# Order of the work where one query tile ends and the next begins, in a hybrid attention layer

## The diff under test

In the last main step of a tile TensorE now does the pieces of that step ahead of the products instead of behind them. VectorE's multiplication by near factors is split into one call per half x. In the first step behind a tile VectorE first moves out the pieces finished in the step before, multiplies half 0, waits for the products, copies the three accumulator banks, and multiplies half 1; before, it copied first, then multiplied both halves, then moved the pieces out. All other steps keep their order.

```diff
--- before.py
+++ after.py
@@ -1186,7 +1186,7 @@
                     st = steps[n]
                     if n + 1 < N:
                         logits(n + 1)
-                    ahead = st.first or st.kind == 'loc'
+                    ahead = st.first or st.last or st.kind == 'loc'
                     if not ahead:
                         products(n)
                     for u, part in filler[n]:
@@ -1310,38 +1310,37 @@
                         after_self()
                         dve.bn_aggr(out=mv[:, r * 2:r * 2 + 2], in_=bnst[:]).then_inc(S['ln'], 1)
 
-            def near_blocks(n):
+            def near_block(n, x):
+
                 st = steps[n]
+                if not st.mult[x]:
+                    return
+                W.wait_ge('xa' if x == 0 else 'xb', n + 1)
                 if st.kind == 'loc':
                     W.wait_ge('ew', 8)
                     c = st.c
-                    for x in range(2):
-                        W.wait_ge('xa' if x == 0 else 'xb', n + 1)
-                        qb, places, width, strip = st.slots[x]
-                        c0, w = 0, width
-                        if st.p == 1 and st.t == 3 and qb == 3:
-                            at = dap(PT[n % 2], x * 1024, [[2048, 128], [512, 2], [1, 128]])
-                            dve.tensor_tensor(out=at, in0=at, in1=dap(EXW, 1024 + 2 * c * 128, [[2048, 128], [128, 2], [1, 128]]), op=ALU.mult)
-                            c0, w, strip = 128, 256, 128
-                        elif st.p == 1 and st.t == 0 and qb == 0:
-                            at = dap(PT[n % 2], x * 1024 + 256, [[2048, 128], [512, 2], [1, 128]])
-                            dve.tensor_tensor(out=at, in0=at, in1=dap(EXW, 2 * c * 128, [[2048, 128], [128, 2], [1, 128]]), op=ALU.mult)
-                            w = 256
-                        at = dap(PT[n % 2], x * 1024 + c0, [[2048, 128], [512, 2], [1, w]])
-                        dve.tensor_tensor(out=at, in0=at, in1=dap(EW, 2 * c * 384 + strip, [[3072, 128], [384, 2], [1, w]]),
-                                          op=ALU.mult).then_inc(S['nm'], 1)
+                    qb, places, width, strip = st.slots[x]
+                    c0, w = 0, width
+                    if st.p == 1 and st.t == 3 and qb == 3:
+                        at = dap(PT[n % 2], x * 1024, [[2048, 128], [512, 2], [1, 128]])
+                        dve.tensor_tensor(out=at, in0=at, in1=dap(EXW, 1024 + 2 * c * 128, [[2048, 128], [128, 2], [1, 128]]), op=ALU.mult)
+                        c0, w, strip = 128, 256, 128
+                    elif st.p == 1 and st.t == 0 and qb == 0:
+                        at = dap(PT[n % 2], x * 1024 + 256, [[2048, 128], [512, 2], [1, 128]])
+                        dve.tensor_tensor(out=at, in0=at, in1=dap(EXW, 2 * c * 128, [[2048, 128], [128, 2], [1, 128]]), op=ALU.mult)
+                        w = 256
+                    at = dap(PT[n % 2], x * 1024 + c0, [[2048, 128], [512, 2], [1, w]])
+                    dve.tensor_tensor(out=at, in0=at, in1=dap(EW, 2 * c * 384 + strip, [[3072, 128], [384, 2], [1, w]]),
+                                      op=ALU.mult).then_inc(S['nm'], 1)
                     return
-                both = [(s, near_of(st.p, st.t, 2 * st.g + s)) for s in range(2)]
-                both = [(s, r) for s, r in both if r is not None]
-                for s, (strip, sc_, q0, w) in both:
-                    W.wait_ge('xa' if s == 0 else 'xb', n + 1)
-                    if strip in ('L', 'R'):
-                        W.wait_ge('eb', 2 * st.ph)
-                        t, o, pitch = EB[st.ph % 2], sc_ + (0 if strip == 'L' else 384), 768
-                    else:
-                        t, o, pitch = EX, sc_ + (0 if strip == 'XL' else 128), 256
-                    at = dap(PT[n % 2], s * 1024 + q0, [[2048, 128], [512, 2], [1, w]])
-                    dve.tensor_tensor(out=at, in0=at, in1=dap(t, o, [[pitch, 128], [0, 2], [1, w]]), op=ALU.mult).then_inc(S['nm'], 1)
+                strip, sc_, q0, w = near_of(st.p, st.t, 2 * st.g + x)
+                if strip in ('L', 'R'):
+                    W.wait_ge('eb', 2 * st.ph)
+                    t, o, pitch = EB[st.ph % 2], sc_ + (0 if strip == 'L' else 384), 768
+                else:
+                    t, o, pitch = EX, sc_ + (0 if strip == 'XL' else 128), 256
+                at = dap(PT[n % 2], x * 1024 + q0, [[2048, 128], [512, 2], [1, w]])
+                dve.tensor_tensor(out=at, in0=at, in1=dap(t, o, [[pitch, 128], [0, 2], [1, w]]), op=ALU.mult).then_inc(S['nm'], 1)
 
             def local_norm(n):
 
@@ -1363,16 +1362,23 @@
                 norm = T.norm_at.get(n)
                 if norm is not None and norm[1] == 0:
                     gi = norm[0]
+                    for u in T.done_at[n - 1]:
+                        evacuate(u)
+                    if n < N:
+                        near_block(n, 0)
                     W.wait_ge('pv', T.last_step[gi] + 1)
                     for bank in range(3):
-                        w = 390 if bank < 2 else 260
-                        w -= 1
+                        w = 389 if bank < 2 else 259
                         dve.tensor_copy(out=OA[:, bank * 390:bank * 390 + w], in_=psB[:, bank * 512:bank * 512 + w]).then_inc(S['ae'], 1)
-                if n < N and steps[n].near:
-                    near_blocks(n)
-                if n > 0:
-                    for u in T.done_at[n - 1]:
-                        evacuate(u)
+                    if n < N:
+                        near_block(n, 1)
+                else:
+                    if n < N:
+                        near_block(n, 0)
+                        near_block(n, 1)
+                    if n > 0:
+                        for u in T.done_at[n - 1]:
+                            evacuate(u)
                 if 0 < n <= N and steps[n - 1].kind == 'loc':
                     local_norm(n - 1)
                 if norm is not None:
```

## The computation

```python
def window_gqa(q, k, v, sink, rel_bias):            # 8 heads of 64, 2 KV heads, window of 128 keys to each side
    ...
    logits = jnp.where(valid[None, :, None, None], logits + bias[None, None], NEG_INF)
    s = sink.reshape(HKV_A, G_A)[None, None, :, :, None, None].astype(jnp.float32)
    m = jnp.maximum(jnp.max(logits, -1, keepdims=True), s)
    e = jnp.exp(logits - m)
    p = e / (jnp.sum(e, -1, keepdims=True) + jnp.exp(s - m))
    o = jnp.einsum('bnhgqk,bnkhd->bnqhgd', p.astype(v.dtype), vw)
...
def diff_attention(q, k, v, lq1, lk1, lq2, lk2, subln_w, rel_bias, lambda_init):   # 4 heads, all keys
    ...
        bias = table[t5_bucket(kpos[None, :] - qpos[:, None])].transpose(2, 0, 1)
        logits = jnp.einsum('bqhmd,bkhmd->bhmqk', qb, kh).astype(jnp.float32) * (HEAD_DIM ** -0.5)
        p = jax.nn.softmax(logits + bias[None, :, None], axis=-1)
        w = p[:, :, 0] - lam * p[:, :, 1]
        return jnp.einsum('bhqk,bkhe->bqhe', w.astype(vh.dtype), vh)
    ...
    o = rms_norm(o, subln_w) * (1.0 - lambda_init)
...
def hybrid_layer(x, c, w_in, w_out, w_ada, b_ada, ln_g, ln_b, sink,
                 lq1, lk1, lq2, lk2, subln_w, rel_bias, lambda_init):
    mod = jax.nn.silu(c) @ w_ada + b_ada
    shift, scale, gate = jnp.split(mod, 3, axis=-1)
    u = x * (1.0 + scale[:, None]) + shift[:, None]
    proj = u @ w_in
    qa, ka, va, ga, qb, kb, vb, gb = jnp.split(proj, SPLIT_OFFSETS, axis=-1)
    oa = window_gqa(qa, ka, va, sink, rel_bias) * jax.nn.silu(ga)
    ob = diff_attention(qb, kb, vb, lq1, lk1, lq2, lk2, subln_w, rel_bias, lambda_init) * jax.nn.silu(gb)
    h = jnp.concatenate([oa, ob], axis=-1) @ w_out
    return layer_norm(ALPHA * x + gate[:, None] * h, ln_g, ln_b)
```

## The kernel as it stood

| what | value |
|---|---|
| time, median of 3 (lowest to highest) | 3174.37 us (3108.12 to 3430.23) |
| the profiled execution: its time, its span | 3101.57 us, 3099.9 us |
| spans of the 8 cores | 3095.0 to 3099.9 us |
| mean granted TensorE clock | 0.980 |
| TensorE matmuls busy | 2792.2 us (90%) |
| ScalarE busy | 2382.8 us (77%) |
| VectorE busy | 1259.7 us (41%) |
| chain that ended last | PE 72%, ACT 11%, issue 9%, DVE 4%, DMA 4% |

### Profiler output for the unedited kernel

How to read it: one execution, slowest core, us unless ns; L and a number is a source line. 1 busy time by engine, 2 the same in 40 slices (tenths; PEclk the granted TensorE clock), 3 DMA queues, 4 the chain that set the end, 5 groups by cost and what they waited for, 6 DMA issues and landing times.

```text
span 3099.9 us, 77282 instructions; the slowest of 8 cores (3095.0 to 3099.9 us)
## 1 busy us (share of the span) xinstructions
PE 2792.2 (90%) x30327; PEld 1762.9 (57%) x30672; DVE 1259.7 (41%) x2378; ACT 2382.8 (77%) x2407; POOL 288.0 (9%) x336
## 2 busy tenths in 40 slices
PE   6689898989989999889999999999999999899984
PEld 1555655656555556556655666655666555565552
DVE  0224535344453534544445443255222443243444
ACT  1378887877878888778877888877888888868882
POOL 3010010000110001110011010111000000020011
PEclk9889999999999999999999999999999999999998
DMA  9664233214242322423244242435332131132212
GB/s 235 139 145 100 80 91 89 61 49 113 58 123 61 89 66 58 120 99 122 100 130 140 112 127 95 141 124 145 113 114 52 64 98 69 73 139 71 71 71 90
DMA packets 119799, 312.70 MB, mean 101 GB/s; under 512 B 42772, under 2 KB 68756, under 8 KB 97944
## 3 DMA queue, kind: packets, MB, share of 16 engines
q1 hardware_dynamic: 69656, 268.93, 24.7%
q0 software_dynamic: 49792, 38.81, 9.8%
HBM read 283.58 MB, written 62.92 MB: 112 GB/s over the span
## 4 chain that ended last, share of the span: by engine, by line
PE 72%; ACT 11%; issue 9%; DVE 4%; DMA 4%; SPq 0%; POOL 0%; ACTq 0%; DVEq 0%; POOLq 0%
PE ps_psB L1107 26%; PE ps_psA L1070 16%; PE ps_psC L1141 9%; ACT sb_PT L1227 6%; PE ps_psC L1150 6%; PE ps_psC L697 5%; PE ps_psC L1178 5%; ACT sb_PT L1225 3%; DMA sb_XC<-xp 1%; PE ps_psB L1093 1%; ACT sb_PT L1215 1%; DMA sb_WX<-w_in 1%; DVE sb_PT L1331 1%; DMA sb_WA<-w_ada 1%; DMA utp<-sb_WA 1%
## 5 line engine op out<-in xcount | busy, mean ns | idle before, releaser
L1107 PE MATMUL ps_psB<-sb_VA,sb_PT 128*128 128x129 bf16 x16384 | 1110.2, 221 | 2.0 <-DVE sb_PT L1344 2.0
L1107 PEld LDWEIGHTS ps_psB<-sb_VA,sb_PT 128*128 128x128 bf16 x16384 | 936.2, 98 | 281.5 <-issue 273.0
L1225 ACT ACTIVATE sb_PT<-ps_psA,sb_cfar 128x1024 bf16<-128x1024 f32 x640 | 712.9, 1114 | 251.5 <-PE ps_psA L1070 249.3
L1070 PE MATMUL ps_psA<-sb_QT,sb_KT 64*128 64x512 bf16 x4096 | 706.0, 383 | 112.0 <-ACT sb_PT L1227 94.2
L1227 ACT ACTIVATE sb_PT<-ps_psA,sb_cfar 128x1024 bf16<-128x1024 f32 x640 | 710.8, 1111 | 0.0
L1225 ACT ACTIVATE sb_PT<-ps_psA,sb_farS 128x1024 bf16<-128x1024 f32 x384 | 427.9, 1114 | 155.8 <-PE ps_psA L1070 155.5
L1070 PEld LDWEIGHTS ps_psA<-sb_QT,sb_KT 64*128 64x128 bf16 x4096 | 202.1, 93 | 549.2 <-issue 487.7
L1227 ACT ACTIVATE sb_PT<-ps_psA,sb_farS 128x1024 bf16<-128x1024 f32 x384 | 426.0, 1109 | 0.0
L1150 PE MATMUL ps_psC<-sb_UR,sb_WX 128*128 128x512 bf16 x791 | 200.4, 377 | 29.7 <-DMA sb_WX<-w_in 12.0
L1178 PE MATMUL ps_psC<-sb_WX,sb_OTL 128*128 128x512 bf16 x694 | 179.3, 381 | 21.2 <-DMA sb_OTL<-ot 8.9
L1141 PE MATMUL ps_psC<-sb_UR,sb_Wqg 128*128 128x512 bf16 x660 | 178.9, 389 | 19.5 <-DVE sb_QT L1272 9.5
(11 more groups left out here) (126 smaller groups left out, 2052.9 us busy)
## 6 DMA issues: line engine op xcount, KB each, us to landing
sb_UR<-uts SPq DMA_DIRECT2D x89, 1024.0 KB, 4.9
sb_UR<-utp SPq DMA_DIRECT2D x46, 1024.0 KB, 5.1
sb_XBF<-xs POOLq DMA_DIRECT2D x16, 1024.0 KB, 13.5
uts<-sb_UR SPq DMA_DIRECT2D x16, 1024.0 KB, 8.8
sb_ZA<-xp SPq DMA_DIRECT2D x32, 512.0 KB, 5.7
yp<-sb_ZA SPq DMA_DIRECT2D x32, 512.0 KB, 2.7
sb_WA<-w_ada SPq DMA_DIRECT2D x8, 1536.0 KB, 16.4
ot<-sb_OS SPq DMA_DIRECT2D x96, 128.0 KB, 1.7
```

Source lines behind the costliest of these rows:

```text
L1070: ins = pe.matmul(out=psA[:, x * 1024 + m * 512:x * 1024 + (m + 1) * 512], lhsT=KT[m * 64:(m + 1) * 64, pos * 128:(pos + 1) * 128], rhs=QT ...
L1107: ins = pe.matmul(out=psB[:, o:o + 129], lhsT=PT[n % 2][:, c0:c0 + 128], rhs=VA[:, pos * 130:pos * 130 + 129], start=(st.first and x == 0 ...
L1225: act.activation(out=PT[n % 2][:, 0:1024], in_=psA[:, 0:1024], func=AF.Exp, bias=bias).then_inc(S['xa'], 1)
```

## A guess before measuring

The prediction took TensorE, busy 90% of the span, as the bound. It summed about 3.6 us at 12 local starts and less than 1 us elsewhere to some 4 us of 3100, forecasting no change: 3112 us likeliest, range 3090 to 3190.

## Measured

The kernel now needs 0.57% less time.

The changed kernel took 3095.91 us (median of 6 runs, 3094.72 to 3188.63) beside 3119.61 us (6 runs) for the kernel before: ratio 0.9943, 95% interval 0.9917 to 0.997, so a little faster. Some executions are slowed on a whole die, whatever the kernel, and the ratios leave them out; those of the kernel before that were kept took 3108 to 3128 us here, but 3104 us in the median in each of the two later comparisons. The profiled executions differ by 6 us (table). So the gain lies somewhere between 6 us and the 18 us of this ratio.

The account below looks back on a forecast made before the run.

Parts of the forecast that it names:

- Step 1: Tile's last step: nearly always has no piece to move ahead of the products, so TensorE's order hardly changes.
- Step 2: Tile ends without near factors in the next step: the three copies come as before, 1.37 us, ending before products need them.
- Step 3: 12 tiles beginning with local steps: first factor fills VectorE's idle time; step's end moves some 0.3 us, not 1.28.
- Step 4: Whole kernel: 12 x 0.3 us, about 3.6, plus less than 1 us from five other starts: some 4 us of 3100.
- the cap: Local starts: all waits of local products for factors, 17.8 us in 15 waits, limit the gain.
- Step 5: Whole kernel: no change, likeliest 3112 us, from 3090 to 3190; chance of staying within 2% 0.94.

## Review

### Why the prediction was right in its verdict and short in its sum

**Main cause.** The kernel became faster mostly because TensorE's clock no longer falls behind most of the local starts, the 12 places where a tile of queries ends and the local steps of the windowed attention follow. Before, the products of the first local step waited for both VectorE's copies of the accumulators and the near factors, in one gap of 1.28 us (1.06 to 1.42 us at ten of the twelve), and at 57 of 96 starts (12 on each of 8 cores) the granted clock then stood at 0.50 for about 3.4 us. With the first factor ahead of the copies, half of the local products run inside the gap, its longest piece is 0.92 us, and drops stand at 15 of 96. Two experiments show it. With VectorE's new order kept, but all local products made to wait for the second factor, the time went back to that of the kernel before (ratios 1.001 and 0.9996 in two runs), with drops at 60 of 96. With VectorE's old order kept and the gap filled with 16 matmuls whose results nobody uses, no drop was left in the 10 us behind a start, and the ten tiles behind local starts whose lengths can be compared became 6.75 us shorter. The whole change made them 10.4 us shorter (694.35 to 683.93).

**What a drop costs.** In the tile behind the third local start (copies at about 622 us) of the kernel before the distance to the next copies is 56.26 us on a core without a drop and 57.67 and 57.72 us on two with one: 1.4 us. Over all ten comparable tiles the fill saved 6.75 us for 6.4 drops per core, 1.1 us each. Two of the filled tiles had a drop 12 to 14 us behind the start, which takes 0.8 us off the fill's gain; whether part of the rest of a drop's cost falls into waits that come anyway is not shown.

**Step 1, the matmul piece moved ahead of the products in a tile's last step would change nothing, since that step has none: right.** TensorE's instructions stand in the same order in both kernels, and with all of the change but the local starts the ratio was 1.001 (0.9993 to 1.0028).

**Step 2, tile ends followed by ordinary main steps stay as they are: right.** From the products of one step to those of the next over such an end it is 3.63 us in both, and an undisturbed tile takes, for instance, 44.3 us in both. Where VectorE's order differed ahead of main steps, the copies moved by 0.3 to 0.4 us, and the next tile gave all or most of it back.

**Step 3, the local products end some 0.3 us sooner at each of 12 starts, not 1.28: right where there is a gap.** They ended 0.28 us sooner (3.71 us behind the start of the last products in place of 3.99). At the third local start, without a drop, the next tile's copies come 56.26 us behind before and 55.79 after; 0.2 us of these 0.47 is only that the copies now start later, behind the first factor (the tile ahead of them grew from 40.65 to 40.85 us), and 0.27 is gain. But at two of the 12 starts TensorE waited for only 0.38 and 0.16 us ahead of these products, so there was less to win there.

**Step 4, the sum of about 4 us: too small, and this is the step that failed.** The forecast was 12 times the 0.3 us that the products gain, less than 1 us from other starts, and no term for the clock. Measured were 6 us at least, up to 18. For the ten tiles it can be shown: 10.4 us shorter, 1.9 us given back in the other tiles, mostly because the copies start later, net 8.5. The shortest length of each of the ten on any core, which has no drop in it, fell by 4.0 us in all, so that the direct gain is about 2 us net. The other 6.5 us go with the 5.1 drops fewer per core, about 1.3 us each. The clock was readable before the forecast: in the kernel before, core 2, it was 0.91 from 1053.50 to 1057.00 us, at a local start, and 1.00 from 1011.00 to 1014.50, at a plain tile end. The waits of local products for factors, 17.8 us in all, were taken as the cap; they fell by only 3.5 us, to 14.3, while the time fell by more, because a wait is priced there without the slower matmuls behind it.

**Step 5, within 2% and within 3090 to 3190 us: right.** 3095.91 us; the likeliest 3112 us stood 16 us too high. A range of 100 us would have held with the clock or without it, so it says nothing for the sum.

The Trainium skill, in TensorE: Matmul & The Clock Gate, Part 1: The HAM clock gate, says that activity lifts a throttle between two rates, 1.2 and 2.4 GHz, and that the point of change varies from run to run. The trace agrees: the recorded clock of the kernel before and of the changed one is either 0.50 or 1.00, and the same instructions met between 5 and 9 drops at 12 local starts, depending on the core.

What stays open: the ratio of the first comparison, 0.9943, is larger than what the traces account for (6 us between median core spans), and its runs of the kernel before were slower than those of later comparisons. The spans also differ by less than the 8.5 us of the tiles: the first tile ended 2.0 us later in the changed kernel's profiled execution (206.9 us in place of 205.0, mean of the cores), ahead of anything that the change touches, and the two tiles left out were 0.8 us longer together. The fill's gain in the time, 4 to 5 us, is about half of what was expected. And the change shortens the longest gap as well as putting matmuls into it; no run separates the two, so which of them keeps the clock up is not shown.

### What to carry to other kernels

Price a gap of TensorE with the clock behind it: look at the granted clock in the few microseconds after each kind of stage change, on several cores, before multiplying a wait's length by its count. Where two waits in a row empty TensorE, letting a part of the work run between them can be worth more than the time by which it starts sooner. Moving instructions that no tile's plan actually contains changes nothing; compare the order of the instructions before you credit it.

### What the hardware showed that was not expected

- A gap of 1.28 us was followed by about 3.4 us at half clock in more than half of the places (57 of 80 with gaps of 1.06 to 1.42 us); a gap of 0.92 us right behind 0.35 us of the local products mostly was not (15 of 80, of 0.92 or 0.98 us), and gaps of at most 0.38 us never (0 of 16).
- The same start with the same instructions has a drop on some cores and none on others, 4 to 7 of 8 at each of the ten starts with a long gap; what decides it is not shown. Where it is absent, cores agree closely, 55.78 to 55.81 us for one tile on all eight.
- 16 matmuls of 128 columns whose results nobody uses, 1.07 us, kept the clock up for at least 7 us behind every one of the 96 starts, and cost next to nothing: 56.26 us for a tile without a drop, as in the kernel before.
